# A second requester: the down weights of refilled experts asked for by ScalarE instead of SyncE

### Which function is being tuned?

```python
def _moe(h, router_w, router_b, w_gate_up, b_gate_up, w_down, b_down):
    ...
    top_val, top_idx = lax.top_k(logits, TOP_K)            # 4 of 32
    gates = jax.nn.softmax(top_val, axis=-1)
    ...
    gu = jnp.einsum('nrd,ndf->nrf', xb, w_gate_up[block_e]) + b_gate_up[block_e][:, None, :]
    gate = jnp.minimum(gu[..., :EXPERT_FF], SWIGLU_LIMIT)
    up = jnp.clip(gu[..., EXPERT_FF:], -SWIGLU_LIMIT, SWIGLU_LIMIT)
    act = (up + 1.0) * gate * jax.nn.sigmoid(SWIGLU_ALPHA * gate)
    y = jnp.einsum('nrf,nfd->nrd', act, w_down[block_e]) + b_down[block_e][:, None, :]
    ...

for l in range(2):
    ...
    x = x + mix @ w_out[l]
    x = x + _moe(_rms_norm(x, norm2_g[l]), ...)
```

### What does the change do?

SyncE keeps the first six places and all gate/up refills. The 27 down refills of a layer leave SyncE's loop. ScalarE asks for them in its own instruction stream, on its own DMA queue, at the end of the turn in which it has copied the down products of the freeing group; it reads the expert's number with a `value_load` of its own. Slots, sizes and semaphores of the transfers are the same.

```diff
@@ SyncE
                 for g in range(GROUPS):
                     free_up = [j for j in range(RING, N) if group_of[j - RING].n == g]
-                    free_down = [j for j in range(RING, N) if group_of[j - RING].n == g - 1]
...
                             load_up(j)
-                    if free_down:
-                        sp_.wait_ge(*dn_ps.at(l, 2 * g))
-                    for j in free_down:
-                        load_down(j)
@@ ScalarE
+                def load_down(j):
+
+                    e = place_of(j)
+                    if j == SPARE:
+                        alone(act, *list_ok.at(l, SPARE_STEPS))
+                    n = act.value_load(ids[0:1, e:e + 1], min_val=0, max_val=E - 1)
+                    act.dma_start(down_w[slot_of(j)], one(experts, l * E + n)[:, GU:SLOT]).then_inc(down_in[slot_of(j)].sem, 16)
+
                 def down_out(p):
...
                         down_out(before)
                     if p.n == 1:
                         tiles_out(1, 1, 2)
+                    if before:
+                        for j in range(RING, N):
+                            if group_of[j - RING].n == before.n:
+                                load_down(j)
```

### What does the profiler show before the change?

How to read it: one execution, slowest core, us unless ns; L and a number is a source line. 1 busy time by engine, 2 the same in 40 slices (tenths; PEclk the granted TensorE clock), 3 DMA queues, 4 the chain that set the end, 5 groups by cost and what they waited for, 6 DMA issues and landing times.

```text
span 723.8 us, 9615 instructions
## 1 busy us (share of the span) xinstructions
PE 685.5 (95%) x3422; PEld 336.7 (47%) x3422; DVE 311.6 (43%) x823; ACT 164.4 (23%) x401; POOL 68.7 (9%) x94
## 2 busy tenths in 40 slices
PE   5999999899999999996999999989999999999966
PEld 3477445635444424342345855545544444234512
DVE  2278653654533412222252976456544333122303
ACT  2014442222111201111221054231212321121201
POOL 1046202000000000000010551310000000000000
PEclk9999999999999999997999999999999999999989
DMA  9990574298999999999799308733979999999992
GB/s 349 438 398 2 200 334 175 73 369 324 404 425 422 427 427 426 426 423 421 322 422 429 147 0 360 301 115 118 421 321 405 428 422 428 422 427 422 431 417 107
DMA packets 25041, 241.22 MB, mean 333 GB/s; under 512 B 2784, under 2 KB 3168, under 8 KB 4768
## 3 DMA queue, kind: packets, MB, share of 16 engines
q1 hardware_dynamic: 24992, 240.58, 80.3%
HBM read 239.52 MB, written 1.05 MB: 332 GB/s over the span
## 4 chain that ended last, share of the span: by engine, by line
PE 83%; DMA 9%; DVE 4%; SPq 1%; issue 1%; ACT 1%; DVEq 0%
PE bank L755 26%; PE bank L784 12%; PE bank L630 7%; DMA ring<-experts 7%; PE bank L531 7%; PE bank L727 7%; PE bank L543 6%; PE bank L796 5%; PE bank L557 4%; DMA ring<-w_in 2%; PE bank L769 1%; PE bank L745 1%; PE bank L613 1%; PE bank L584 1%; PE bank L599 1%
## 5 line engine op out<-in xcount | busy, mean ns | idle before, releaser
L755 PE MATMUL bank<-ring,tokens 128*64 128x512 f32 (+1 forms) x704 | 190.9, 607 | 0.0
L1371 DVE TENSOR_SCALAR slot_home<-bank 128x256 fp32r<-128x256 f32 x26 | 11.0, 425 | 199.2 <-PE bank L771 199.2
L784 PE MATMUL bank<-ring,act_turned 128*64 128x512 f32 (+1 forms) x352 | 95.9, 598 | 0.9 <-ACT act_turned L1662 0.9
L755 PE MATMUL bank<-slot,tokens 128*64 128x512 f32 (+1 forms) x192 | 92.0, 620 | 0.0
L755 PEld LDWEIGHTS bank<-ring,tokens 128*64 128x64 f32 (+1 forms) x704 | 52.3, 127 | 72.1 <-issue 72.1
L755 PE MATMUL bank<-gate_up_slot,tokens 128*64 128x512 f32 (+1 forms) x160 | 74.5, 620 | 0.0
L1662 ACT COPY act_turned<-bank 128x256 f32<-128x256 f32 x26 | 9.7, 372 | 274.1 <-PE bank L771 274.1
L727 PE MATMUL bank<-selection,token_parts 128*128 128x256 f32 x448 | 65.8, 292 | 0.0
L727 PEld LDWEIGHTS bank<-selection,token_parts 128*128 128x128 f32 x448 | 56.6, 190 | 18.2 <-issue 18.0
L630 PE MATMUL bank<-area,hT 128*128 128x512 f32 x128 | 59.8, 605 | 0.2
L531 PE MATMUL bank<-ring,hT 128*128 128x512 f32 x128 | 56.1, 595 | 1.2 <-DMA ring<-w_in 1.0
(11 more groups left out here) (278 smaller groups left out, 845.0 us busy)
## 6 DMA issues: line engine op xcount, KB each, us to landing
ring<-experts SPq DMA_DIRECT2D x38, 2048.0 KB, 20.5
ring<-experts SPq DMA_DIRECT2D x56, 1024.0 KB, 19.1
gate_up_slot<-experts SPq DMA_DIRECT2D x10, 2048.0 KB, 22.1
slot<-experts SPq DMA_DIRECT2D x10, 2048.0 KB, 12.4
ring<-w_in SPq DMA_DIRECT2D x16, 1152.0 KB, 16.4
slot<-experts SPq DMA_DIRECT2D x16, 1024.0 KB, 11.4
hT<-experts SPq DMA_DIRECT2D x10, 1024.0 KB, 21.0
area<-w_out SPq DMA_DIRECT2D x2, 4096.0 KB, 29.4
```

The costliest lines, as they stand in the source:

```text
L755: mm = pe.matmul(bank[0][c:c + w, :], xT[:, p.par, k, p.off + c:p.off + c + w], up_w[slot_of(j)][:, k * 2 * FF:(k + 1) * 2 * FF], start=False,
L784: mm = pe.matmul(bank[1 + h][c:c + w, :], ag[:, k, c:c + w], down_w[slot_of(j)][:, k * D + h * 512:k * D + h * 512 + 512], start=(k == 0), ...
L1371: dve.tensor_scalar(home[:, :], bank[2][:, 0:SEQ], 0.0, None, ALU.is_gt).then_inc(home_ok.sem, 1)
```

### How long did it take before?

| | |
|---|---|
| median of 3 runs | 724.72 us |
| the profiled execution's own time / its span | 725.97 us / 723.8 us |
| TensorE (PE) busy | 685.5 us (95%) |
| VectorE (DVE) / ScalarE (ACT) busy | 311.6 us (43%) / 164.4 us (23%) |
| DMA bytes, mean rate | 241.22 MB, 333 GB/s |
| chain that ended last | PE 83%, DMA 9%, DVE 4% |
| expert weights | 2 MB requests: 20.5 us median to landing (ring), 1 MB: 19.1 us |
| PE waiting for expert weights at L745 | 12.9 us in 2 waits, longest 6.9 us |
| DMA share by fortieths of the span | 9990574298999999999799308733979999999992 |

### Faster or slower?

The edit cost 1.8% of the run time.

The kernel takes 740.06 us (median of 4 runs, 735.32 to 742.5) against 724.68 us before (median of 4 runs, 724.62 to 729.31); the ratio is 1.0182, with a 95% interval of 1.015 to 1.0214. It is slower by 1.8%.

A forecast was written before the change was run, and what follows sets the result against it. Weight transfers on full DMA engines were taken to bound the kernel; down weights overtaking the last group's gate/up weights cost net 8 to 9 us a layer, twice: 724.7 + 17 = 742 us, range 724 to 753, chance of slower 0.80.

The forecast's parts named there:

- full DMA engines bound the second half of the expert stage: Second half of an expert stage: weight transfers bound the kernel, DMA share 1.01 at 427 GB/s from 310 to 330 us.
- the landing of the last group's gate/up weights: Before the last group of four experts: TensorE waits for these weights, landing at 340.25 us; 12.9 us idle over both layers.
- the 0.7 us by which a down request comes later: Down requests, now behind ScalarE's copy: their moment hardly changes, 0.7 us later, since SyncE waited for the same products.
- the requests fall where ScalarE waits anyway: ScalarE's instruction stream: its requests, about 1.1 us each as on SyncE, fall where it waits for TensorE.
- a second queue that gets only a small share: Last group's gate/up weights no longer held up by 7.4 us of down weights; 12.9 us of waits vanish, 712 us; faster 0.06.
- service in the order of request: DMA engines serve both queues in order of request: nothing changes, 725 us; chance of within 1% 0.14.
- 2.1 MB of down weights overtake wholly: Two experts' down weights, asked for at 315.87 us, overtake the last group's gate/up weights: 4.9 us.
- half of another 4.2 MB: Four experts' down weights (9.8 us) share from 333 us on; half gets ahead of the last gate/up bytes.
- 1 to 2 us off for older down weights: Down weights requested at 300 to 303 us (3.1 MB, 7.4 us) no longer stand wholly ahead: perhaps 1 to 2 us back.
- 8 to 9 us a layer: Net loss per layer at the last group's gate/up landing, from the overtaking less what is given back; counted twice.
- 17 us for the two landings: Both layers' net loss, added to 724.7 us for 742 us, since what follows each landing is a fixed chain.

### Why was the prediction right, and where its sizes were off?

**The cause.** The change costs time because down weights on ScalarE's queue get ahead of the gate/up weights of the last group, which TensorE waits for. The ones that do so are the last six of the 27 down requests of a layer. With those six back on SyncE's queue, and the other 21 left with ScalarE, the kernel took 723.9 us, 0.9979 of before (0.9957 to 1.0), where the full change took 740.06 us, 1.0182 of before. With only those six on ScalarE's queue it took 745.16 us, 1.0275 of before.

**What bounds the stage: right.** The prediction said that full DMA engines bound the second half of the expert stage, and that the path goes through the landing of the last group's gate/up weights. The engines moved 426 GB/s with two queues, as with one (427 GB/s). The landing came 6.16 us later in the first layer and 6.94 us in the second, counted from the products that free the slots; these 13.1 us are most of the 15.8 us by which the profiled span grew.

**The moment of the request: right.** The prediction took the 0.7 us by which a down request comes later, behind ScalarE's copy, for harmless. With all requests on SyncE but each down request waiting for ScalarE's copies, the kernel took 726.79 us against 726.01 (1.0011, 0.9987 to 1.0036).

**ScalarE's own time: right.** The prediction said that the requests fall where ScalarE waits anyway. With 21 of 27 requests on it the kernel took 723.9 us, so nothing was lost by them.

**How the engines share: right in kind.** The prediction named two other ways: a second queue that gets only a small share, which would have made the kernel faster, and service in the order of request, which would have changed nothing. Neither happened. While both queues had work, 389 packets of one and 392 of the other moved in 20 us, 5.64 and 2.87 MB, so the second queue got a third of the bytes.

**The size per layer: too large.** The prediction let 2.1 MB of down weights overtake wholly (4.9 us) and half of another 4.2 MB (4.9 us), took 1 to 2 us off for older down weights, and said 8 to 9 us a layer. Measured were 6.2 and 6.9 us. The term that was mis-sized is what the overtaking adds. The prediction counted all of it as new, although before the change 6.3 - 5.3 = 1.0 MB of these down weights had already moved when the gate/up weights landed, in the same queue. These bytes cost next to nothing: when they were held back, the DMA engines stood at a share of 0.14 in the last 2 us, and the landing came only 0.7 us (first layer) and 0.04 us (second) earlier. With the change 6.3 - 2.7 = 3.6 MB had moved; only the difference, 2.6 MB, costs, and at 424 GB/s it is the 6.2 us.

**The rest of that sum: right by luck.** The two other estimates were both too small and cancel. With the six requests alone on ScalarE's queue 4.8 MB got ahead, so of the 4.2 MB it was not half but about 2.7 MB. Against that, the older down weights in ScalarE's queue save more than the 1 to 2 us given back: without them in it the landing moved 8.9 and 9.4 us instead of 6.2 and 6.9, some 2.6 us a layer. The reason given for this term was wrong as well. The prediction let the older down weights fall partly behind the gate/up weights, but they still landed ahead (TensorE, waiting for the last of them, went on at 329.71 us, and the gate/up weights landed at 348.10 us). They save time because the six late ones stand behind them in ScalarE's queue. Together the prediction's terms stand for 3.3 to 3.8 MB that get ahead, and 3.6 MB did.

**The total: close, helped by what it left out.** 742 us was forecast for 740.06 us, with 17 us for the two landings where 13.1 us were measured. Another 3.0 us of the 15.8 us come from stretches with the two mixers, where TensorE's granted clock was lower in places (0.68 against 0.83 from 90 to 100 us, 1.2 GHz for more of the time), and 0.3 us are given back elsewhere. The prediction had no term for this. It isn't shown to be an effect of the change. The first 1.69 us are there when the first expert stage begins, at 138.34 against 136.65 us, and ScalarE's first request comes at 168.37 us. With all requests on SyncE's queue the clock from 90 to 100 us was 0.74. Longer waits before the second mixer don't slow it either: with the six requests alone on ScalarE's queue TensorE waited up to 15.8 us, and the stretch from the first layer's end to the second expert stage still took only 501.09 - 372.25 = 128.84 us, against 130.12 us before and 131.42 us with the change, at a mean clock of 1.00 (375 to 513 us; 0.98 in the same 138 us of the changed kernel).

Runs of one kernel differ by as much: the kernel before took between 721.39 and 727.87 us in 20 runs, and the changed kernel's runs spread from 735.32 us at a mean clock of 0.983 to 742.5 us at 0.972. That the total came within 2 us is luck by these few us.

### What carries over to other kernels?

When the DMA engines are full (426 GB/s here with one queue or two), a queue is for the most part an order, and the order is worth time at the point where the next group waits for the last bytes. Moving requests that aren't urgent to a second queue gives them a share of the engines beside the urgent ones, here a third of the bytes with rows half as long; six requests of 27 made the whole loss, 1.8%. So count which transfers are in flight with the one on the path, keep those behind it in its queue, and move only the others. Holding the less urgent ones back until the urgent ones have landed was no better here (729.97 us): TensorE then waited 3.0 us for them in the second layer's last group.

### What was not expected of the hardware?

- Part of the less urgent bytes in one queue are nearly free. About 1.0 MB of later transfers had moved when an earlier 8.4 MB landed. Kept away, they left the engines at 0.73 and then 0.14 busy over the last 4 us (311 and 57 GB/s), and the landing hardly moved (36.58 and 36.19 us against 37.27 and 36.23). So a batch of transfers ends in a stretch in which the 16 engines are on average partly idle; which of them end last stays open.
- Fewer requests on the second queue cost more: with the last six of a layer alone on it the kernel took 1.0275 of before, with all 27 together 1.0182. In an empty second queue the late ones move at once and get 4.8 MB ahead; behind older ones they get 3.6 MB ahead.
- The wait before the last group costs clock as well, but no more with the change than before. Between 336 and 340 us of the kernel before TensorE does nothing and its granted clock is at 0.50 (1.2 GHz). The last group's 64 gate/up products then take 9.48 us in the first layer and 8.30 us in the second, where those of the third last group take 7.05 us; with the change they take 8.81 and 8.84 us. Over the whole span the mean clock is lower in the kernels with long waits, but it doesn't follow their length: with the last six down requests of a layer alone on ScalarE, TensorE waited 15.8 us in the longest wait and its mean clock was 0.976; with those six alone back on SyncE it was 6.2 us and 0.989; with the change 11.9 us and 0.971.
